# Sample caches cast in DRAM during the prompt's passes, and the samples' attention rebuilt over all heads behind the output pass

## The chip, the cores and the metric

The kernel runs on the 8 cores of one Trainium2 chip as one program: each core has its own share of the prompts (half of a sequence of 8192 tokens, with what it needs of the half before) and 16 of the 128 sample sequences. The metric is the device time of one execution, in microseconds, of the slowest core. The time of before is the median of 3 runs, 3516.34 us (3507.44 to 3516.76).

## What is computed

One layer of a decoder. RMSNorm, one input projection whose columns are split between a convolution head group (gate, depthwise convolution of width 31, LayerNorm, swish) and an attention head group; an output projection and the residual; then a gated FFN with a convolution of width 3. The prompts and the samples (8 new tokens for each of 128 sequences) take the same layer; the samples attend to a cache of the last 2048 keys and values. The attention has three dilated windows, merged by their softmax denominators:

```
N_HEADS = 12; HEAD_DIM = 64; D_ATTN = 768; DEC_BATCH = 128; DEC_SEQ = 8
DILATED_GROUPS = ((128, 1), (512, 4), (2048, 16))

def dilated_group_sample(q, kk, vv, window, dilation):
    T = q.shape[1]
    L = kk.shape[1] - T
    n_neigh = window // dilation
    idx = (L + jnp.arange(T))[:, None] - dilation * jnp.arange(n_neigh + 1)[None, :]
    valid = idx >= 0
    idx = jnp.maximum(idx, 0)
    kg = kk[:, idx]
    vg = vv[:, idx]
    s = jnp.einsum('bthd,btjhd->bthj', q, kg) * SCALE
    s = jnp.where(valid[None, :, None, :], s, NEG_INF)
    return softmax_attend(s, vg, 'bthj,btjhd->bthd')

def dilated_attention_sample(q, k, v, k_buf, v_buf):
    kk = jnp.concatenate([k_buf, k], axis=1)
    vv = jnp.concatenate([v_buf, v], axis=1)
    res = [dilated_group_sample(q, kk, vv, w, d) for (w, d) in DILATED_GROUPS]
    return merge_dilation_groups([r[0] for r in res], [r[1] for r in res], q.dtype)
```

Merging by denominators is the same as one softmax in which a key counts as often as it lies in a window. So the kernel takes exponentials once, multiplies them with a mask of small counts, and divides by the sum.

## The kernel before

The program is a row of stages. Each is one call of `run_block` (L104) with one function for each engine, and ends when all five engines are through; names within a stage are those of tiles (`sb` in SBUF, `ps` in PSUM), and every wait is written out by hand as a semaphore (`S("name").at(key)`).

1. Weights (to 66 us). 2. **Prompt projections**, `p1_*` (L299 to L812), 13 tiles t of 512 tokens (t = 0 has 128): SyncE loads the token blocks `xt` (L754), ACT squares and scales (L432, L448), PE transposes and projects (L323, L340, L347), ACT and DVE evacuate. K, Q, V go to DRAM (`ktd`, `qtd`, `vd`) for the attention. From t = 5 on, DVE runs the convolution's 31 taps (L649, 62 instructions a tile). POOL (`p1_gpsimd`, L704) fills columns of ones, copies the last 30 columns of the gate `glu` for the next tile (L728), and from t = 9 casts K and V.

3. **Sample stage**, 746 to 1309 us, `s_*` (L852 to L1140). First RMSNorm and projections of the 128 sample tokens (tokens `xts`, L1127; mask `smf`, L1125; convolution state `scaS`, L1128), the taps (L1067), LayerNorm, Q and the transposed new keys `KNT`. Then attention: for each of 16 sequences and each of 6 head pairs, PE transposes 12 blocks of 128 cached keys (L929, L931 into `trs[1]`, L936 into `trs[0]`), DVE (L1094) and ACT (L1021) copy them to `KTs`, PE multiplies them with a zero-padded query of 16 columns `Qz` (L945 to L948), ACT takes the exponential (L1026), DVE multiplies with the mask (L1096), and PE adds up values and denominators (L958 to L966). Rows that only the window of stride 16 needs are taken by residue, 8 of each 16 (`KA`, `VA`); the last 512 rows in full (`KB`, `VB`). POOL loads them from `ck` and `cv` (float32) into bfloat16 tiles with 4 casting DMAs for each sequence, two sequences ahead (L1119 to L1122). At the end, the samples' output projection (L974), residual, and a store.

4. **Prompt attention**, `p2_*` (L1213 to L1473), 1309 to 1909 us: 6 head pairs, 49 units each; scores (L1227, L1233), exponential (L1345), values (L1290). POOL's program is only its loads: `KT`, `QT` and five parts of `VW` for each head pair (L1416 to L1425), two head pairs at the start, each later one when the head pair before the last has been read. SyncE moves row sums to DRAM and back (`dend`, `rdend`, `rb`).

5. **Output pass**, `p3_*` (L1484 to L1556), 1909 to 2062 us, streams residual blocks `xr` in (SyncE, L1554) and out (ACT, L1514), with 16 matmuls for each (L1508). 6. Weights of the FFN, FFN (to 3413 us), the samples' FFN (to 3513 us).

Tiles of a stage are freed at its end; the output projection's weights `wouta`, `wouto` live until the end of the output pass.

## Time and profile before

| what | value |
|---|---|
| runs, median (lowest to highest) | 3516.34 us (3507.44 to 3516.76) |
| the profiled execution: its time | 3514.95 us |
| its span, core 6 (all cores 3475.5 to 3513.1) | 3513.1 us |
| PE, DVE, ACT, POOL busy | 2424.0, 1605.6, 1437.0, 394.4 us |
| DMA moved | 347.25 MB |

The profiled execution is one run; times within it are microseconds from the first instruction on core 6. The time of the run is 1.85 us longer than the span. Engines are PE (TensorE), PEld (its weight loads), DVE (VectorE), ACT (ScalarE), POOL (GpSimd), SP (SyncE). "Granted clock" is the TensorE clock as a share of 2.4 GHz, so 0.50 is 1.2 GHz. The DMA share is the mean busy share of the 16 DMA engines of the core. In a wait, "A <- B" says that A sat idle until B was done.

### The profile page before, as it was taken

To read this page: it belongs to the slowest core of one execution; us is meant where nothing else is said; L and a number is where in the kernel's file an instruction comes from. 1 tells how busy PE (TensorE), PEld (TensorE's weight loads), DVE (VectorE), ACT (ScalarE), POOL (GpSimd) and SP (SyncE) were. 2 spreads that over 40 slices of the span, in tenths; PEclk is the share of its full clock that TensorE was granted. 3 is DMA by queue.
4 is the path that set the end of the run, shared out by engine and by line. 5 is a ranking of instruction groups with operands and counts; after the bars stand their busy time and mean duration, and the time that the engine had idled before them with its cause. 6 is when DMAs were issued, how large, how long until landed. Compare 5 with 4: busy or idle time off the path is not lost. (4 is left out here: it accounts for less than half of the span.)

```text
span 3513.1 us, 62971 instructions; the slowest of 8 cores (3475.5 to 3513.1 us)
## 1 busy us (share of the span) xinstructions
PE 2424.0 (69%) x20712; PEld 1555.1 (44%) x20882; DVE 1605.6 (46%) x3195; ACT 1437.0 (41%) x2608; POOL 394.4 (11%) x932
## 2 busy tenths in 40 slices
PE   0977767723555547777786841887888888888876
PEld 0543333313444443344443311665665565565544
DVE  1178878833222212344343311655555455555433
ACT  2755445421111114444553002455544455544432
POOL 0000001110000010000000000222222222222210
PEclk9999888865555558898898965999999999899987
DMA  7432233264999955444413986010000010000000
GB/s 219 154 115 68 71 107 102 92 137 76 166 167 162 163 108 186 129 133 136 136 38 103 320 231 235 7 43 25 25 25 25 31 39 30 25 25 25 27 34 11
DMA packets 128203, 347.25 MB, mean 99 GB/s; under 512 B 27454, under 2 KB 69662, under 8 KB 119084
## 3 DMA queue, kind: packets, MB, share of 16 engines
q0 software_dynamic: 22800, 134.98, 18.2%
q1 hardware_dynamic: 100476, 191.47, 16.6%
q10 hardware_dynamic: 4608, 16.78, 1.3%
q8 instruction: 172, 2.82, 0.3%
q14 instruction: 147, 1.20, 0.1%
HBM read 338.86 MB, written 88.56 MB: 122 GB/s over the span
## 5 line engine op out<-in xcount | busy, mean ns | idle before, releaser
L1689 PE MATMUL pg<-h2T,wg_sb 128*128 128x256 bf16 x2816 | 381.1, 280 | 147.3 <-ACT gbuf L1764 141.2
L1345 ACT ACTIVATE pt<-sc 128x1024 bf16<-128x1024 f32 x288 | 294.8, 1024 | 271.4 <-PE sc L1233 271.3
L649 DVE SCALAR_TENSOR_TENSOR cacc<-glu,caw_sb,cacc 128x512 f32<-128x512 f32 x480 | 368.6, 768 | 46.1 <-DVE cacc L649 0.9
L1693 PE MATMUL pu<-h2T,wu_sb 128*128 128x256 bf16 x2816 | 377.3, 279 | 0.0
L1842 DVE SCALAR_TENSOR_TENSOR gcv<-gbuf,fcw_sb,gcv 128x256 f32<-128x256 f32 x704 | 340.8, 484 | 74.6 <-DVE gcv L1842 0.9
L1689 PEld LDWEIGHTS pg<-h2T,wg_sb 128*128 128x128 bf16 x2816 | 271.9, 100 | 214.3 <-issue 175.0
L1663 PE MATMUL pd<-wd_sb,uT 128*128 128x512 bf16 x1376 | 310.1, 379 | 46.9 <-DVE xm L1805 45.2
L1693 PEld LDWEIGHTS pu<-h2T,wu_sb 128*128 128x128 bf16 x2816 | 281.8, 100 | 38.2
L1290 PE MATMUL ac<-pt,VW 128*128 128x128 bf16 (+3 forms) x2028 | 205.9, 235 | 115.4 <-DVE nd L1391 81.0
L340 PE MATMUL pj<-hT,win_sb 128*128 128x512 bf16 (+1 forms) x1050 | 236.6, 383 | 50.6 <-DVE hT L616 41.3
L1749 ACT ACTIVATE gcv<-gcv 128x256 f32<-128x256 f32 x352 | 146.7, 417 | 273.0 <-DVE gcv L1842 271.5
L1663 PEld LDWEIGHTS pd<-wd_sb,uT 128*128 128x128 bf16 x1408 | 134.3, 98 | 219.1 <-issue 67.5
L1290 PEld LDWEIGHTS ac<-pt,VW 128*128 128x128 bf16 x2028 | 125.5, 100 | 191.4 <-issue 181.0
L347 PE MATMUL pj<-win_sb,hT 128*128 128x512 bf16 (+1 forms) x886 | 191.5, 372 | 11.9 <-DVE lnB L662 9.5
L1838 DVE TENSOR_SCALAR gcv<-gbuf,fcw_sb,fcb_sb 128x256 f32<-128x256 f32 x352 | 143.4, 407 | 121.2 <-POOL gbuf L1876 71.0
L340 PEld LDWEIGHTS pj<-hT,win_sb 128*128 128x128 bf16 x1072 | 106.0, 102 | 179.3 <-issue 70.0
L1227 PE MATMUL sc<-mb,identb 128*128 128x512 bf16 x502 | 167.3, 405 | 21.3 <-DMA QT<-qtd 16.4
L1021 ACT ACTIVATE KTs<-trs 128x512 bf16<-128x512 bf16 x96 | 57.3, 597 | 246.3 <-PE trs L936 246.0
L1094 DVE COPY KTs<-trs 128x1024 bf16<-128x1024 bf16 x96 | 66.4, 691 | 200.4 <-PE trs L931 195.4
L1805 DVE TENSOR_TENSOR xm<-xm,pd 128x512 f32<-128x512 f32 x64 | 44.0, 688 | 234.5 <-PE pd L1663 234.0
L1819 DVE TENSOR_TENSOR uT<-gcv,upsb 128x256 bf16<-128x256 f32 x352 | 147.2, 418 | 6.9 <-ACT gcv L1749 5.7
L1762 ACT ACTIVATE upsb<-pu 128x256 f32<-128x256 f32 x352 | 130.8, 371 | 47.6 <-PE pu L1693 45.3
(270 smaller groups left out, 3605.0 us busy)
## 6 DMA issues: line engine op xcount, KB each, us to landing
xt<-xp SPq DMA_DIRECT2D x49, 512.0 KB, 7.9
KA<-ck POOLq DMA_DIRECT2D x16, 1536.0 KB, 13.2
VA<-cv POOLq DMA_DIRECT2D x16, 1536.0 KB, 24.7
xm<-xmid SPq DMA_DIRECT2D x33, 512.0 KB, 5.3
xr<-xp SPq DMA_DIRECT2D x32, 512.0 KB, 16.2
xmid<-xr ACTq DMA_DIRECT2D x32, 512.0 KB, 9.0
y<-xo SPq DMA_DIRECT2D x32, 512.0 KB, 3.0
vd<-Vst SPq DMA_DIRECT2D x72, 192.0 KB, 2.8
```

The lines of the kernel that those rows point to most:

```text
L340: m = pe.matmul(p[:, 0:width(t)], lhsT, h[:, c, 0:width(t)], start=(c == 0), stop=(c == 7))
L347: m = pe.matmul(p[:, 0:n], hT[t % 2][:, c, 128 * b:128 * b + 128], win_sb[:, c, col0:col0 + n], start=(c == 0), stop=(c == 7))
L649: dve.scalar_tensor_tensor(out=c, in0=g[:, f, k:k + cw(t)], scalar=caw_sb[:, f, k:k + 1], in1=c, op0=ALU.mult, op1=ALU.add).then_inc(*S("t ...
L1227: pe.matmul(s[:, 512 * h:512 * h + nm], identb[:, :], mb[:, 0:nm], start=True, stop=False, skip_group_check=True)
L1290: return pe.matmul(out, vo(par, blk, h), rhs, start=st, stop=True, skip_group_check=True)
L1345: act.activation(out=pt[n % 3][:, :], in_=sc[n % 3][:, :], func=AF.Exp, scale=SCALE).then_inc(*S("exp").done(n))
L1663: m = pe.matmul(pd[:, :], uT[t2 % 2][:, ff, 128 * jcol:128 * jcol + 128], wd_sb[:, ff, 512 * nh:512 * nh + 512], start=(ff == 0), stop=(ff ...
L1689: m = pe.matmul(p[:, 0:256], wg_sb[:, c, ff * 128:(ff + 1) * 128], h[:, c, 0:256], start=(c == 0), stop=(c == 7))
L1693: m = pe.matmul(p[:, 0:256], wu_sb[:, c, ff * 128:(ff + 1) * 128], h[:, c, 0:256], start=(c == 0), stop=(c == 7))
L1749: act.activation(out=gcvs[ff % 4][:, 0:256], in_=gcvs[ff % 4][:, 0:256], func=AF.Silu).then_inc(*S("f_silu").done(n))
L1819: dve.tensor_tensor(out=uT[t2 % 2][:, ff, 0:256], in0=gcvs[ff % 4][:, 0:256], in1=upsbs[ff % 4][:, 0:256], op=ALU.mult).then_inc(*S("f_u") ...
L1842: dve.scalar_tensor_tensor(out=gc[:, 0:256], in0=gb[:, k:k + 256], scalar=fcw_sb[:, ff, k:k + 1], in1=gc[:, 0:256], op0=ALU.mult, op1=ALU. ...
```

## The change

Four new internal DRAM tensors hold each sequence's cached keys and values in bfloat16. Four POOL DMAs for each sequence, `cast_cache`, fill them while other stages run: sequence 0 at the start of the prompt projections, 1 and 2 after the gate of tile 4, then one for each gate up to tile 11 (so 1 to 9), 10 and 11 in the sample stage, 12 to 15 in the prompt attention, whose own loads are issued by ACT instead of POOL. The residue rows are taken of the first 1536 rows alone. The sample stage keeps only projections and convolution; it stores queries, new keys and values and the convolution's result in DRAM. A new stage behind the output pass loads the bfloat16 tiles and works through 32 half-sequences u (even: 768 residue keys; odd: 512 last keys and 8 new ones) with a query tile of 96 columns (12 heads x 8 tokens) that is zero outside a head pair's own rows, so that one group of six matmuls gives the scores of all heads for up to 512 keys. Semaphores whose names begin with d_over_ live across stages. In a cut diff (alike parts of DMA and tile declarations left out):

```diff
+    def cast_cache(pool, s):
+        for src, da, db in ((ck, kad, kbd), (cv, vad, vbd)):
+            pool.dma_start(out=da[s].rearrange("(g q) f -> g q f", q=8), in_=src[s, 0:1536, :].rearrange("(g q) f -> g q f", q=16)[:, 0:8, :]
+                           ).then_inc(*S("d_over_cast").done((s, da.tensor.name), 16))
+            pool.dma_start(out=db[s], in_=src[s, 1536:2048, :]).then_inc(*S("d_over_cast").done((s, db.tensor.name), 16))
...
                     ones(0, False)
                     ones(1, False)
+                    cast_cache(pool, 0)
                     ones(1, True)
...
                     pool.tensor_copy(out=glu[1][:, :, 0:30], in_=gpre[:, :, 2:32]).then_inc(*S("hist").done(4))
+                    cast_cache(pool, 1)
                     for t in range(5, 13):
+                        if t > 5:
+                            w.wait_ge(*S("glu").at((t - 1, 1)))
+                        cast_cache(pool, t - 3)
...
+                    for hp in range(6):
+                        p = pj_take(("Q", hp), "s_ev_act")
+                        for c in range(8):
+                            m = pe.matmul(p[:, 0:128], win_sb[:, c, (4 + hp) * 128:(5 + hp) * 128], hTs[:, c, :], start=(c == 0), stop=(c == 7))
+                        m.then_inc(*S("s_pj_full").done(("Q", hp)))
...
+                    for k, f in [(k, f) for k in range(31) for f in range(2)]:
                         cv_ = caccS[:, f, :].rearrange("p (s t) -> p s t", s=16)
...
+                        if k == 0:
+                            dve.tensor_scalar(out=cv_, in0=gluSF[:, f, :, 0:8], scalar1=caw_sb[:, f, 0:1], scalar2=cab_sb[:, f:f + 1], op0=ALU.mult,
+                                              op1=ALU.add).then_inc(*S("s_tap").done((f, 0)))
+                            continue
+                        w.wait_ge(*S("s_tap").at((f, k - 1)))
+                        dve.scalar_tensor_tensor(out=cv_, in0=gluSF[:, f, :, k:k + 8], scalar=caw_sb[:, f, k:k + 1], in1=cv_, op0=ALU.mult,
+                                                 op1=ALU.add).then_inc(*S("s_tap").done((f, k)))
...
+                    w.wait_ge(*S("s_ev_act").at(("in", 4)))
+                    w.wait_ge(*S("s_ev_dve").at(("in", 5)))
+                    dve.tensor_copy(out=KN[:, :], in_=tmS[:, 1280:2048]).then_inc(*S("s_new").done("k"))
+                    dve.tensor_copy(out=VN[:, :], in_=tmS[:, 2048:2816]).then_inc(*S("s_new").done("v"))
...
+                    w.wait_ge(*S("s_hb").at(0))
+                    for s in (10, 11):
+                        cast_cache(pool, s)
...
-                    sp.dma_start(out=smf[:, :], in_=smaskd[:, :]).then_inc(*S("d_smf").done(0, 16))
+                    sp.dma_start(out=xts[:, :], in_=xs[:, :]).then_inc(*S("d_xs").done(0, 16))
                     sp.dma_start(out=identf[:, :], in_=identd[:, :]).then_inc(*S("d_identf").done(0, 16))
-                    sp.dma_start(out=xts[:, :], in_=xs[:, :]).then_inc(*S("d_xs").done(0, 16))
...
-                    w.wait_ge(*S("s_ev_dve").at(("o", 1)))
-                    sp.dma_start(out=xmid[33 * 128:34 * 128, :], in_=xts[:, :]).then_inc(*S("d_xmids").done("sample", 16))
-                    w.wait_ge(*S("d_xmids").at("sample"))
+                    for hp in range(6):
+                        w.wait_ge(*S("s_ev_act").at(("Q", hp)))
+                    sp.dma_start(out=sqd[:, :, :], in_=QS[:, :, :]).then_inc(*S("d_out_s").done("sqd", 16))
+                    for f in range(2):
+                        w.wait_ge(*S("s_aT").at(f))
+                    sp.dma_start(out=satd[:, :, :], in_=aTs[:, :, :]).then_inc(*S("d_out_s").done("satd", 16))
+                    w.wait_ge(*S("s_new").at("k"))
+                    sp.dma_start(out=skd[:, :], in_=KN[:, :]).then_inc(*S("d_out_s").done("skd", 16))
+                    w.wait_ge(*S("s_new").at("v"))
+                    sp.dma_start(out=svd[:, :], in_=VN[:, :]).then_inc(*S("d_out_s").done("svd", 16))
                     w.wait_ge(*S("d_out_s").total())
...
+                def load(hp):
+                    par = hp % 2
+                    if hp >= 2:
+                        w.wait_ge(*S("pv1").at((hp - 1) * NU - 1))
+                    kq, dv = S("d_kq%d" % par), S("d_v%d" % par)
+                    v = VW[par]
+                    act.dma_start(out=KT[par][:, :], in_=ktd[hp]).then_inc(*kq.done((hp, "k"), 16))
+                    act.dma_start(out=QT[par][:, :], in_=qtd[hp]).then_inc(*kq.done((hp, "q"), 16))
...
+                load(0)
+                load(1)
                 for n, (hp, u) in enumerate(units):
+                    if u == 3 and 1 <= hp < 5:
+                        load(hp + 1)
...
+                for hp in range(4):
+                    if hp > 0:
+                        w.wait_ge(*S("pv1").at(hp * NU - 1))
+                    cast_cache(pool, 12 + hp)
...
+            def a_tensor(pe, w):
+                def turn_keys(u):
+                    s = u // 2
+                    K, name = (KA, "d_KA%d") if u % 2 == 0 else (KB, "d_KB%d")
+                    w.wait_ge(*S(name % (s % 2)).at(s))
+                    for hp in range(6):
+                        if u > 0 or hp > 1:
+                            before = (u, hp - 2) if hp > 1 else (u - 1, hp + 4)
+                            w.wait_ge(*S("KT_act" if hp % 2 else "KT_dve").at(before))
+                        for j, n in chunks(u):
+                            m = pe.transpose(out=tr[hp % 2][:, 128 * j:128 * j + n], in_=K[s % 2][0:n, j, 128 * hp:128 * hp + 128], identity=identb[0:n, 0:n])
...
+                    for c0, c1 in ((0, 512), (512, ncols(u))):
+                        for hp in range(6):
+                            m = pe.matmul(sc[0:NQ, c0:c1], Qz[:, s, hp, :], KTs[u % 3][:, hp, c0:c1], start=(hp == 0), stop=(hp == 5))
+                    m.then_inc(*S("sc_full").done(u))
...
+                        lhsT = pTs[u % 2][0:n, NQ * j:NQ * j + NQ]
+                        pe.matmul(pv[0:NQ, 0:384], lhsT, V[s % 2][0:n, j, 0:384], start=st, stop=True, skip_group_check=True)
+                        pe.matmul(pv[0:NQ, 512:896], lhsT, V[s % 2][0:n, j, 384:768], start=st, stop=True, skip_group_check=True)
+                        m = pe.matmul(pv[0:NQ, 896:897], lhsT, onec[0:n, :], start=False, stop=True, skip_group_check=True)
+                    m.then_inc(*S("pv_full").done(u))
...
+                        m = pe.matmul(po[:, 8 * hp:8 * hp + 8], ons[s % 2][:, 128 * hp:128 * hp + 128], seb[:, :], start=True, stop=True)
...
+                turn_keys(0)
+                turn_keys(1)
+                w.wait_ge(*S("Qz").at("act"))
+                w.wait_ge(*S("Qz").at("dve"))
+                scores(0)
+                for u in range(NS):
+                    if u + 2 < NS:
+                        turn_keys(u + 2)
+                    turn_weights(u)
+                    if u + 1 < NS:
+                        scores(u + 1)
+                    if u % 2 == 0 and u > 0:
+                        pick(u // 2 - 1)
+                    values(u)
+                pick(15)
...
+                def keys(u):
+                    for hp in (1, 3, 5):
+                        w.wait_ge(*S("tr_full").at((u, hp)))
+                        if u >= 3 and hp == 1:
+                            w.wait_ge(*S("sc_full").at(u - 3))
+                        act.activation(out=KTs[u % 3][:, hp, 0:ncols(u)], in_=tr[1][:, 0:ncols(u)], func=AF.Copy).then_inc(*S("KT_act").done((u, hp)))
...
+                    act.activation(out=pts[u % 2][:, 0:ncols(u)], in_=sc[0:NQ, 0:ncols(u)], func=AF.Exp, scale=SCALE).then_inc(*S("exp").done(u))
...
+                for u in range(NS):
+                    cut(u)
+                    if u + 2 < NS:
+                        keys(u + 2, (0,))
+                    if u % 2 == 0 and u > 0:
+                        norm(u // 2 - 1)
+                    if u + 2 < NS:
+                        keys(u + 2, (2, 4))
+                    weights(u)
+                    if u % 2 == 0 and u > 0:
+                        out(u // 2 - 1)
...
+            def a_gpsimd(pool, w):
+                pool.memset(onec[:, :], 1.0)
+                pool.memset(Qz[:, :, :, :].rearrange("p a b c -> p (a b c)"), 0.0).then_inc(*S("Qclear").done(0))
+            def a_sync(sp, w):
+                w.wait_ge(*S("d_over_cast").total())
+                def keys(s):
+                    if s >= 2:
+                        w.wait_ge(*S("tr_full").at((2 * s - 4, 5)))
...
+                sp.dma_start(out=SQ[:, :, :], in_=sqd[:, :, :]).then_inc(*S("d_SQ").done(0, 16))
+                keys(0)
+                for dst, src in ((smf[:, :], smaskd[:, :]), (blf[:, :], blkd[:, :]), (sef[:, :], seld[:, :]), (aTt[:, :, :], satd[:, :, :]),
+                                 (xtt[:, :], xs[:, :])):
+                    sp.dma_start(out=dst, in_=src).then_inc(*S("d_sc").done(src.tensor.name, 16))
+                for s in range(1, 17):
+                    if s < 16:
+                        keys(s)
+                    values(s - 1)
+                w.wait_ge(*S("o_add").at(0))
+                w.wait_ge(*S("o_add").at(1))
```

## Rows read from the trace of the kernel before

**Rows 1.** Span and mean granted clock of the slowest core

```profile
core 6: 3513.1 us, clock 0.828
```

**Rows 2.** Windows: span; PE, PEld, DVE, ACT, POOL busy (x count); granted clock; DMA share; GB/s

```profile
66.00:170.00 104.00, 85.49 (x574) 51.34 (x584) 12.59 (x22) 78.37 (x121) 2.63 (x2) 0.98 0.51 168
170.00:743.00 573.00, 403.55 (x2005) 197.04 (x2042) 455.88 (x670) 289.18 (x388) 39.51 (x42) 0.86 0.27 94
...
836.50:1299.00 462.50, 254.61 (x4896) 224.47 (x4896) 102.38 (x224) 90.40 (x225) 29.74 (x56) 0.50 0.82 144
1321.00:1909.00 588.00, 451.60 (x4570) 242.28 (x4644) 242.35 (x414) 297.20 (x295) 23.02 (x28) 0.89 0.39 117
1920.00:2062.00 142.00, 121.87 (x501) 54.13 (x512) 43.62 (x64) 0.00 (x0) 1.40 (x2) 0.89 0.85 287
```

**Rows 3.** Waits, 836.5 to 1299 us: engine, line, releaser: total us, times, longest

```profile
ACT KTs L1021 <- PE trs L936: 246.0, 91, 4.0
...
PE nums L958 <- DVE pts L1096: 94.4, 96, 2.1
...
PE scs L945 <- ACT KTs L1021: 80.0, 94, 1.3
...
PE trs L929 <- DMA VB<-cv: 29.2, 12, 4.4
```

**Rows 4.** 836.5 to 1299 us: groups of instructions, the timeline, and trs alone (window)

```profile
L1021 ACT ACTIVATE KTs<-trs 128x512 bf16<-128x512 bf16 x96 | 57.3, 597 | 246.3 <-PE trs L936 246.0
...
1294.80 0.26 PE L945 MATMUL scs<-Qz,KTs 128*128 128x16 bf16 x4 [0.84 <-ACT KTs L1021]
...
836.50:1299.00 462.50, 137.63 (x1152) 114.44 (x1152) 66.35 (x96) 57.32 (x96) 0.50 0.82 144
```

**Rows 5.** The projections of the samples: waits, the taps, the timeline

```profile
ACT L979 <- DMA xts<-xs: 15.4, 1, 15.4
...
PE pjs L882 <- DMA scaS<-sca: 8.5, 1, 8.5
...
L1067 DVE SCALAR_TENSOR_TENSOR caccS<-gluSF,caw_sb,caccS x60: 350/351/354, 791.0 to 818.5; 128x128 f32<-128x128 f32 x60
...
746.90 1.38 POOL L1110 MEMSET Qz<- 128x1536 bf16 x1
```

**Rows 6.** DMA issues: size of each, median us to landing

```profile
VW<-vd POOLq DMA_DIRECT2D x6, 1632.0 KB, 27.0
...
smf<-smask SPq DMA_DIRECT2D x1, 768.0 KB, 5.5
...
scaS<-sca SPq DMA_DIRECT2D x1, 480.0 KB, 37.1
...
scfS<-scf SPq DMA_DIRECT2D x1, 352.0 KB, 4.5
```

**Rows 7.** Prompt projections, 66 to 746 us: a group, and a wait of their start

```profile
L649 DVE SCALAR_TENSOR_TENSOR cacc<-glu,caw_sb,cacc 128x512 f32<-128x512 f32 x480 | 368.6, 768 | 46.1 <-DVE cacc L649 0.9
...
ACT L432 <- DMA xt<-xp: 8.5, 1, 8.5
```

**Rows 8.** Prompt attention: waits of its start, issues on POOL (duration ns), the exponential

```profile
PE sc L1227 <- DMA QT<-qtd: 16.4, 1, 16.4
PE ac L1290 <- DMA VW<-vd: 16.0, 1, 16.0
...
L1416 POOL DMA_DIRECT2D KT<-ktd x6: 533/552/569, 1308.9 to 1717.4; - x6
...
L1424 POOL DMA_DIRECT2D VW<-vd x6: 1788/1801/1806, 1312.2 to 1720.8; - x6
...
L1345 ACT ACTIVATE pt<-sc 128x1024 bf16<-128x1024 f32 x288 | 294.8, 1024 | 271.4 <-PE sc L1233 271.3
```

**Rows 9.** Output pass: DMA issues (duration ns min/median/max)

```profile
L1554 SPq DMA_DIRECT2D xr<-xp x32: 327/712/5866, 1913.7 to 2028.1; - x32
L1514 ACTq DMA_DIRECT2D xmid<-xr x32: 325/326/500, 1931.0 to 2057.1; - x32
```

More of the change, by code:

```diff
@@ L75, in retire @@
         self.spare += [(s.sem, s.value) for name, s in self.all.items() if not name.startswith("d_")]
-        self.all = {}
+        self.all = {name: s for name, s in self.all.items() if name.startswith("d_over_")}
+        for s in self.all.values():
+            s.base = s.value
         self.stage += 1
@@ L150, in build_program @@
     flagsd = din("flags", [128, 8])
-    smaskd = din("smask", [128, 16 * 96])
+    smaskd = din("smask", [96, 1288])
+    blkd = din("blk", [96, 768])
+    seld = din("sel", [96, 8])
     y = dout("y", [NMAIN * TT, D])
@@ L905, in s_tensor @@
-                    for hp in range(6):
-                        p = pj_take(("K", hp), "s_ev_act")
-                        if hp < 2:
-                            w.wait_ge(*S("s_Q_act").at(4 + hp))
-                        for c in range(8):
-                            m = pe.matmul(p[:, 0:128], win_sb[:, c, (10 + hp) * 128:(11 + hp) * 128], hTs[:, c, :], start=(c == 0), stop=(c == 7))
-                        m.then_inc(*S("s_pj_full").done(("K", hp)))
-                    w.wait_ge(*S("s_Q_act").at(5))
@@ L2082, in _consts @@
     ident = np.eye(128, dtype=np.float32)
-    sm = np.zeros((128, 16, 96), np.float32)
-    m_ = np.arange(128)
-    for r in range(4):
-        for t in range(8):
-            d4 = ((t % 4) == r) * np.where(t >= 4, m_ >= 1, True)
-            d1 = (4 * m_ + r >= 384 + t)
-            for hh in range(2):
-                sm[:, :, 16 * r + 8 * hh + t] = (d4.astype(np.float32) + d1.astype(np.float32))[:, None]
-    sm[:, :, 64:80] = 1.0
-    for s in range(16):
-        for u in range(8):
-            for t in range(8):
-                mult = float(u <= t) + float(u <= t and (t - u) % 4 == 0) + float(u == t)
-                for hh in range(2):
-                    sm[8 * s + u, s, 80 + 8 * hh + t] = mult
-    return m2, mpre, ident, sm.reshape(128, 16 * 96)
+    t_ = np.tile(np.arange(8), 12)[:, None]
+    p_ = np.arange(128)[None, :]
+    sm = np.zeros((96, 1288), np.float32)
+    for j in range(6):
+        sm[:, 128 * j:128 * j + 128] = (6 * p_ + j) % 8 == t_
+    for r in range(4):
+        d4 = (t_ % 4 == r) & ((t_ < 4) | (p_ >= 1))
+        d1 = 4 * p_ + r >= 384 + t_
+        d16 = (4 * p_ + r) % 16 == t_
+        sm[:, 768 + 128 * r:896 + 128 * r] = d4.astype(np.float32) + d1 + d16
+    u_ = np.arange(8)[None, :]
+    sm[:, 1280:1288] = (u_ <= t_).astype(np.float32) + ((u_ <= t_) & ((t_ - u_) % 4 == 0)) + (u_ == t_)
+    blk = (np.arange(96)[:, None] // 8 == np.arange(768)[None, :] // 64).astype(np.float32)
+    sel = (t_ == u_).astype(np.float32)
+    return m2, mpre, ident, sm, blk, sel
 _NC_CACHE = {}
@@ L2134 @@
         "m2": m2, "mpre": mpre, "ident": ident,
[L2135 removed]
+        "smask": smask, "blk": blk, "sel": sel,
     }
```

367 lines of the change are left out of this document (187 added, 180 removed).

## The prediction

> **What bounds the kernel now.** I looked first at the span of each core: core 6 ends last [rows 1], so all that follows is its. Then busy time stretch by stretch [rows 2], because the change moves work between stages that have different limits. The sample stage runs from 746 to 1309. Its attention alone takes 462.5 us, with PE busy 255 us at the lower clock level, 1.2 GHz (granted 0.50), and DVE and ACT busy 102 and 90. No engine is full, and the DMA share of 0.82 is the nearest to a limit. The waits of that stretch [rows 3] say who sets the pace: ACT waits 246 us for PE's transposes, PE waits 80 us for ACT's copy and 94 us for DVE's masked weights, and only 29 us for a load. So it is a chain. Each of 96 units (16 sequences, 6 head pairs) takes 462.5 / 96 = 4.8 us: 12 transposes, then their copy to SBUF (0.60 us on ACT, DVE beside it) while PE idles 0.84 us [rows 4], small score matmuls, an exponential, a mask, small value matmuls, each waiting for the one before. The projections ahead (746 to 836.5) are a second chain: ACT waits 15.4 us for the tokens, which are issued behind a 768 KB mask, PE 8.5 us for the convolution state, and 62 taps follow on DVE [rows 5].
>
> **Removed from the sample stage.** Attention goes (836.5 to 1299), and the output projection and its store (to 1308.9): -472 us. In the projections: tokens no longer behind the mask, 5.5 us (its landing time [rows 6]); the late state, whose 37.1 us for 480 KB stand beside 4.5 us for a like 352 KB load that had no cast loads around it [rows 6], gives 8 us of PE's wait and brings the taps nearer, another 5; 62 taps taken from the two halves in turn need not wait for the one just before, so they run 0.35 us apart, as long as one lasts, where 60 of them now take from 791.0 to 818.5 [rows 5]: -6. Against that stand four small stores and two copies of 768 columns at the end, +2 us, since they follow LayerNorm. Together -22, from 0 (the casts of sequences 10 and 11 delay the state as the loads do now) to -25. **Sum here: -494.**
>
> **Casts in DRAM.** Each sequence now costs 0.82 x 462.5 / 16 = 23.7 us of all 16 DMA engines for 12 rows per partition, 1536 cache rows of K and of V. The new casts take 1280 rows, so about 20 us each by that row, though they write to DRAM instead of SBUF, which no row shows; 24 us is the upper end. Ten go into the prompt projections, 200 us of engine time against 469 us that are free there (0.49 of 104 and 0.73 of 573 us [rows 2]). After the start that stretch hangs on DVE, busy 456 of 573 us with taps [rows 7], and POOL only queues. The casts are issued in POOL's order before its small copy of the gate history; their issues cost 4 x 0.55 us per cast, as POOL's KT does [rows 8], and the history is needed some tens of us later. At the start, however, ACT works from load to load: it waits 8.5 us for the first block of tokens [rows 7], and the next eight are issued right behind it. POOL issues cast 0 after two small copies, while SyncE is still issuing these. The bounds: nothing, or the whole 20 us of the cast; the nearest row is the state's 37.1 us beside 4.5, which says that a plain load in between keeps a small part of its rate. **+15.**
> The Trainium skill ("DMA: Bandwidth & Descriptors", Queues, rings and completion order) says that an engine takes turns between queue rows, a whole packet at a time. By that rule the blocks would lose half of the engine time while the cast lasts, 10 us; the 37.1 us row agrees in kind and is more.
>
> **Prompt attention.** Its seven loads per head pair move from POOL to ACT's queue. On POOL their issue costs 0.55 us for KT and 1.8 for V's last part [rows 8], some 6 per head pair; ACT's stores in the output pass cost 0.33 [rows 9]. ACT issues all 42 (2 x 7 before the first exponential, where PE waits anyway for data, then 7 at unit 3 of each of head pairs 1 to 4). I take 3 us for each of the four groups in the middle, lower bound 1, upper 40 (below): +12. The start loses 16.4 us to QT and 16.0 to V now [rows 8]; cast 12 queues beside them, 0 to 20, taken +10. Later casts at head-pair starts make the row-sum round trips late, +3. **+25**, from 0 to 60. ACT has room for them: it waits 271 us for scores over the stage [rows 8].
>
> **The new stage.** Per sequence PE passes 7728 columns of K transposes (66 of them), 7728 of scores, 1056 of weight transposes, 8459 of values and 48 to pick heads: 25,019. At the higher clock the output pass did 512 matmuls x 512 columns in 122 us, 0.465 ns a column [rows 2] (501 of the 512 are in the record); at the lower, 1152 transposes x 128 took 137.6 us, 0.93 ns [rows 4]. So 11.6 or 23.3 us. ACT evacuates the odd head pairs from one PSUM tile: 512 columns take 0.597 us and 1024 take 1.024 [rows 4, 8], so a column more is 0.83 ns, 768 columns are 0.81 us and 520 are 0.60. With six transposes (0.36), and 0.3 us for the two handovers (the 0.84 us that PE idles over a copy of 0.60 [rows 4] leave 0.24), the six head pairs of the first half take 3 x 1.5 = 4.4 us and those of the second 3 x 1.2 = 3.5, where PE's work is 3.6. The other 17,291 columns take 8.0 us: 15.9 a sequence, 17 with the waits for mask and weight copies that the order of the work does not cover. DVE's own work is about 7 us. Loads are 3.93 MB; the output pass moved 287 GB/s at a share of 0.85 [rows 2], 13.7 us: just hidden. Fill: stage boundary 3, clearing 9216 columns of Qz at 1.377 / 1536 each, 8.3 [rows 5], its 12 copies and two key turns, 10: 22. Tail with 16 matmuls and a store 8. **22 + 16 x 17 + 8 = +302, say 300**, from 270 to 430.
>
> **Sum:** 3513.1 - 494 + 15 + 25 + 300 = 3359; the execution's time lay 1.9 above its span: 3361. It was 1.4 us under the median of the runs shown, so **3362**.
>
> **Rivals.**
> *The lower clock in the new stage.* The attention of before never left 1.2 GHz, and half of its PE time was transposes. For: 77 of 140 instructions in the new stage transpose. Against: PE would be busy over 0.85 of the time at the lower level, more than in the prompt projections (404 of 573 us at 0.86) [rows 2], which also transpose. By 0.93 ns the sequence takes 16.1 + 5.5 + 4.2 = 25.8, without the 1 us of cover some 8 more than 17: +128, 3490. The Trainium skill ("TensorE: Matmul & The Clock Gate", Part 4: PE-mode transpose) says that the full clock doesn't engage for transposes, which speaks for this rival; the 0.50 of the old attention agrees. Chance 0.17.
> *Slower: ACT held by its loads.* The longest part of V is 1632 KB in runs of 384 bytes, 4352 of them [rows 6]. SyncE's issue of xr took 5.87 us at most against 0.33 at least [rows 9]: an issue can stand until its queue has room. If ACT stands for the landing of its own group (27 us for one part of V [rows 6], with cast packets between, 40 to 45) at unit 3 of four head pairs, PE runs out of weights: 4 x 43 + 20 more at the start = +190, 3550. It becomes slower than before from 39 us per group. Against: the xr median is 0.71. Chance 0.08.
> *The casts contend more.* +30 to 60 in the prompt stages: 3410. For: the state's row [rows 6]. Against: DVE leads the one stage and PE the other, not loads. Chance 0.14.
> *The new stage waits for loads or doesn't overlap.* At the rate of the old attention, 144 GB/s at a share of 0.82 and so 176 if full [rows 2], 3.93 MB need 22.3 us a sequence: 3450. Against: those were casts, and these are plain loads. Chance 0.13.
>
> **How the numbers follow.** The forecast has 0.48: own range 3305 to 3400 (attention period 15 to 19, start costs at their ends). The range 3300 to 3490 takes in the third and fourth rival and the lower clock. About 0.3%, 10 us, is what a measurement of this kernel can tell from no change. Slower is the ACT rival, 0.08, plus 0.01 for several costs together; within it 0.03; faster 0.88.
>
> **What would show it.** Right: sample stage of about 70 us; prompt attention under 620 us with ACT's issues under 2 us each; a stage of about 300 us behind the output pass, granted clock over 0.8 there, PE's waits for ACT's KTs copies ahead of waits for DMA. Wrong: clock 0.5 there; ACT issues of tens of us; xt or KA leading the waits.

## The result: slower, and the profile after

The changed kernel took 3627.59 us (median of 4 runs, 3586.51 to 3726.03). Against the kernel before it was **1.0241 times** as long, 95% interval 1.0154 to 1.0328: slower, where 0.956 was forecast (that it is slower is clear, whether by more than 2% is not). (Ratios here compare undisturbed executions; in others the cores of a die run at a lower clock, and the medians of single kernels hold some of these.) The profiled execution took 3609.9 us; core 6 was again the slowest, with a span of 3608.4. So core 6 is compared with core 6, 3608.4 - 3513.1 = +95.3 us.

Stages of core 6, each from its first DMA issue to that of the next stage:

| stage | before | after | change | forecast |
|---|---|---|---|---|
| weights | 65.7 | 69.2 | +3.5 | 0 |
| prompt projections | 681.1 | 789.7 | +108.6 | +15 |
| sample stage | 562.1 | 85.2 | -476.9 | -494 |
| prompt attention | 601.2 | 777.9 | +176.7 | +25 |
| output pass | 150.1 | 142.1 | -8.0 | 0 |
| new stage | - | 289.4 | +289.4 | +300 |
| FFN and the rest | 1452.9 | 1454.9 | +2.0 | 0 |

The two large terms of the sum, what the samples' attention gives back and what the new stage takes, came out within 20 us each. The loss lies in the two stages that were only to lend their DMA time. The output pass takes 134 to 150 us on the eight cores before and 136 to 145 after, so its 8 us are within what the cores differ by anyway. The windows of the kernel after, columns as in [rows 2]:

```profile
72.00:240.00 168.00, 114.45 (x785) 67.84 (x799) 32.20 (x94) 103.61 (x157) 4.95 (x8) 0.89 0.63 155
240.00:400.00 160.00, 72.61 (x344) 34.67 (x349) 72.65 (x107) 47.42 (x66) 8.43 (x19) 0.75 1.00 139
400.00:858.00 458.00, 305.10 (x1453) 146.73 (x1479) 364.27 (x492) 215.91 (x286) 47.16 (x57) 0.84 0.58 136
858.00:944.00 86.00, 22.08 (x121) 13.66 (x122) 24.36 (x86) 14.01 (x25) 3.97 (x8) 0.58 0.89 127
944.00:1724.00 780.00, 452.59 (x4574) 242.34 (x4650) 243.04 (x414) 297.31 (x301) 7.96 (x16) 0.78 0.46 112
1724.00:1864.00 140.00, 119.66 (x513) 53.98 (x522) 44.91 (x66) 0.00 (x0) 0.00 (x0) 0.95 0.91 304
1880.00:2130.00 250.00, 215.25 (x2117) 158.12 (x2117) 93.87 (x226) 86.90 (x123) 0.00 (x0) 0.97 0.69 245
```

To be seen against [rows 2]: the prompt attention does the same work (PE 452.59 busy, 451.60 before) in 780 us instead of 588, so PE waits; between 240 and 400 us the DMA share is 1.00 and PE is busy 73 of 160 us. The new stage runs at a granted clock of 0.97, so nearly all of it at 2.4 GHz.

**Prompt projections.** Waits from 66 to 858 us, kernel after:

```profile
ACT QTst L476 <- DMA qtd<-QTst: 76.6, 1, 76.6
...
ACT junk L453 <- DMA xt<-xp: 35.0, 3, 18.4
```

In the same stage SyncE's timeline, 250 to 400 us (start, duration, issue):

```profile
263.79 0.38 SPq L797 DMA_DIRECT2D qtd<-QTst  x1
283.35 103.85 SPq L823 DMA_DIRECT2D vd<-Vst  x6
387.31 3.49 SPq L780 DMA_DIRECT2D xt<-xp  x4
```

DMA queues and issues of that stretch (packets, MB, share of the 16 engines; KB, median us to landing; q0 is POOL's queue, q1 SyncE's):

```profile
q0 software_dynamic: 3200, 39.32, 38.3%
q1 hardware_dynamic: 41738, 70.88, 28.7%
...
kad<-ck POOLq DMA_DIRECT2D x10, 1152.0 KB, 16.7
...
vbd<-cv POOLq DMA_DIRECT2D x10, 768.0 KB, 38.0
```

The casts of sequences 1, 2 and 3 are all issued between 240 and 246 us. Behind them the store of Q of tile 5, issued at 263.8, lands 131.5 us later (3.7 us at best), ACT waits 76.6 us for its buffer, and the six stores of V hold SyncE for 103.9 us at their issue. The median store of Q lands after 10.4 us, and in the kernel before all eight took 3.7 to 4.4. It is a matter of packets: over the stage those of q0 are 39.32 MB / 3200 = 12.3 KB and take 0.38 x 792 x 16 / 3200 = 1.5 us each, those of q1 are 1.7 KB and take 0.09 us. From 260 to 380 us, while the store waits, the two queues send the same number of packets:

```profile
q0 software_dynamic: 1051, 12.80, 95.9%
q1 hardware_dynamic: 1050, 1.05, 3.1%
```

So the engines take one of each in turn, and the stores get 3.1% of the engines' time and 1.05 MB in 120 us. By the row of the whole stage a cast took 0.38 x 792 / 10 = 30 us of all engines, not 20.

Up to the gate of tile 4, ahead of the three casts, core 6 lost 34 us: DVE writes that gate 139.9 us from the stage's start, before at 106.0. POOL's copy of its last columns, "the gate copy" from here on, follows at 170.7, before at 133.9 (+37), because POOL first waits until the store of V of tile 4 has landed. On the eight cores the gate copy is 22 to 40 us later than before. From it to the end of the stage, the changed kernel takes 606 to 619 us and the kernel before 546 to 548.

**Prompt attention.** Waits, kernel after:

```profile
ACT pt L1255 <- issue: 184.9, 4, 55.1
...
PE ac L1179 <- ACT pt L1255: 167.9, 6, 49.7
...
DVE OTs L1273 <- DMA rb<-rdend: 99.4, 27, 28.0
...
PE sc L1116 <- DMA QT<-qtd: 68.5, 1, 68.5
ACT L1255 <- issue: 21.1, 1, 21.1
```

ACT's timeline at head pair 1 (the group of loads at unit 3, then the next exponentials):

```profile
1111.78 0.33 ACTq L1231 DMA_DIRECT2D KT<-ktd  x1
...
1114.67 0.72 ACTq L1237 DMA_DIRECT2D VW<-vd  x1
...
1115.62 43.05 ACTq L1239 DMA_DIRECT2D VW<-vd  x1
1158.70 11.53 ACTq L1240 DMA_DIRECT2D VW<-vd  x1
1170.44 2.85 ACT L1255 ACTIVATE pt<-sc 128x1024 bf16<-128x1024 f32 x3 [54.85 <-issue]
```

Against [rows 8]: there POOL issued the same V load in 1.80 us. Here one instruction holds ACT for 43.05 us and the next for 11.53, and the exponential behind them comes 54.85 us late. The groups at head pairs 2 and 3 are alike (41.99 + 12.49 and 39.47 + 12.16 us); that at head pair 4, which has no cast beside it, stands 11.41 + 11.43. Together they make the 184.9 us of "issue" ahead of pt, and PE waits 167.9 us for these exponentials. SyncE's round trips of the row sums are late too (rb, 99.4 us in all, hidden in part), and QT at the start by 68.5 us instead of 16.4.

**New stage.** Groups, 1870 to 2145 us:

```profile
L1583 ACT ACTIVATE KTs<-trk 128x768 bf16<-128x768 bf16 (+1 forms) x96 | 67.9, 707 | 118.5 <-PE trk L1507 118.5
L1518 PE MATMUL sc<-KTs,Qz 128*96 128x512 bf16 (+2 forms) x384 | 66.0, 320 | 0.0
...
L1507 PE MATMUL trk<-identb,KA 128*128 128x128 bf16 x576 | 44.4, 224 | 41.2 <-DVE KTs L1612 28.5 <-DMA KA<-kad 12.3
```

Its period is close to 16 us ((286.5 - 22 - 8) / 16, with the fill and tail of the prediction), with ACT's copies 0.71 us on average, where 0.81 and 0.60 were worked out. What PE waits for in this stretch:

```profile
PE trk L1507 <- DVE KTs L1612: 33.8, 48, 7.9
...
PE trk L1507 <- ACT KTs L1583: 4.2, 17, 0.5
```

### The profile page after: what moved, and what is told of

It is laid out like the page before. It is cut to its first block and busy times, and to the rows that moved or that the text cites. A ratio compares the mean times of both kernels' runs of the same rounds, so it can differ in the third digit from the quotient of the medians.

```text
span 3608.4 us, 57255 instructions; the slowest of 8 cores (3521.6 to 3608.4 us)
## 1 busy us (share of the span) xinstructions
PE 2384.8 (66%) x18007; PEld 1490.2 (41%) x18178; DVE 1597.6 (44%) x3213; ACT 1437.2 (40%) x2518; POOL 364.9 (10%) x890
## 5 line engine op out<-in xcount | busy, mean ns | idle before, releaser
L1255 ACT ACTIVATE pt<-sc 128x1024 bf16<-128x1024 f32 x288 | 293.9, 1024 | 367.1 <-issue 184.9
L1179 PE MATMUL ac<-pt,VW 128*128 128x128 bf16 (+3 forms) x2028 | 203.7, 234 | 271.1 <-ACT pt L1255 167.9
L368 PE MATMUL pj<-win_sb,hT 128*128 128x512 bf16 (+1 forms) x886 | 191.6, 372 | 79.9 <-ACT QTst L476 68.1
L1301 DVE COPY nd<-ac 128x512 f32<-128x512 f32 x96 | 95.7, 1075 | 309.6 <-PE ac L1179 309.4
L1116 PE MATMUL sc<-mb,identb 128*128 128x512 bf16 x501 | 166.8, 404 | 73.6 <-DMA QT<-qtd 68.5
L368 PEld LDWEIGHTS pj<-win_sb,hT 128*128 128x128 bf16 x912 | 92.9, 104 | 166.9 <-issue 100.1
## 6 DMA issues: line engine op xcount, KB each, us to landing
xr<-xp SPq DMA_DIRECT2D x32, 512.0 KB, 16.4
```

The costliest lines, as they stand in the source:

```text
L368: m = pe.matmul(p[:, 0:n], hT[t % 2][:, c, 128 * b:128 * b + 128], win_sb[:, c, col0:col0 + n], start=(c == 0), stop=(c == 7))
L1116: pe.matmul(s[:, 512 * h:512 * h + nm], identb[:, :], mb[:, 0:nm], start=True, stop=False, skip_group_check=True)
L1179: return pe.matmul(out, vo(par, blk, h), rhs, start=st, stop=True, skip_group_check=True)
L1255: act.activation(out=pt[n % 3][:, :], in_=sc[n % 3][:, :], func=AF.Exp, scale=SCALE).then_inc(*S("exp").done(n))
```

## The experiments

Each kernel ran on the same chip as the kernel before, next to it. Stage lengths are of the profiled execution, on all eight cores where a range is given. With casts beside them the two cores of a pair (0 and 1, 2 and 3, ...) come apart (see the last section), so kernels with casts are compared by ranges and averages over the eight.

### e1: the loads of the prompt attention back on POOL

```diff
-                load(0)          # act.dma_start, in p2_scalar
-                load(1)
+                load(0)          # pool.dma_start, in p2_gpsimd
+                load(1)
+                cast_cache(pool, 12)
+                for hp in range(2, 6):
+                    load(hp)
+                    if hp < 5:
+                        cast_cache(pool, 11 + hp)
```

> The loads of the prompt attention go back from ACT's queue to POOL's, each group ahead of the cast of its head pair; all else is as in the changed kernel. Theory 1 (ACT stands at the issue of its long V load, 42 us in a row, while a cast shares the DMA engines, and PE runs out of weights): the prompt attention falls from 780 us to 610 to 640, the whole time by 140 to 170 us. Theory 2 (the casts starve whatever the stage loads and the round trips of its row sums, whoever issues): it stays above 700 us, the whole time falls by less than 80.

Measured: ratio to before 0.9795 (0.9716 to 0.9874), profiled 3448.66 us. The prompt attention took 607 to 636 us on the eight cores (743 to 778 in the changed kernel); the prompt projections still 761 to 784. POOL issues the long V load in 1.8 us each time. Theory 1 holds: the choice of queue, with the loads ahead of the casts in it, is worth some 160 us, 142 of them in the stage itself on average, and makes the difference between slower and faster than before.

### e2: no casts in the prompt attention

The last four sequences read the copies of the first four, so their outputs are those of other caches.

```diff
-                for hp in range(4):
-                    if hp > 0:
-                        w.wait_ge(*S("pv1").at(hp * NU - 1))
-                    cast_cache(pool, 12 + hp)
```

> The casts of sequences 12 to 15 are left out, and the new stage reads the copies of sequences 0 to 3 in their place; ACT keeps the loads. Theory 1 (ACT stands because cast packets take turns with its packets): the issue of the long V load takes 1 to 3 us each time, not 42, and the prompt attention 595 to 615 us, the time falls by 165 to 185 us. Theory 3 (ACT's queue holds no more than so many descriptors, and stands for any load of 4352 runs): the issue stays at 30 to 42 us and the time falls by less than 40 us.

Measured: profiled 3479.05 us (3609.9 in the changed kernel), its span 3477.5 us (core 1), prompt attention 644 to 656 us. ACT's waits there, and one of its groups of loads:

```profile
ACT pt L1255 <- issue: 97.7, 4, 25.2
```

```profile
1068.11 1.02 ACT L1255 ACTIVATE pt<-sc 128x1024 bf16<-128x1024 f32 x1 [0.56 <-PE sc L1122]
...
1072.82 13.04 ACTq L1239 DMA_DIRECT2D VW<-vd  x1
1085.89 11.90 ACTq L1240 DMA_DIRECT2D VW<-vd  x1
```

Neither theory as it was stated: without a single cast ACT still stands 13.04 + 11.90 us at the last two loads of a group, 25 us, four times. A cast beside the group raises that to 55. The stage is longer than in e1, which has all its casts, so ACT's queue costs more than the casts do. The reading that fits both: the queue takes only a part of the group at once, and ACT stands until the rest fits; how long depends on how fast the engines drain it.

### e7: only the short runs off ACT's queue

```diff
-   act.dma_start(out=v[:, C1:CE, :], ...)      # 4352 runs of 384 bytes
-   act.dma_start(out=v[:, CE, :], ...)
+   pool.dma_start(out=v[:, C1:CE, :], ...)     # ahead of the cast
+   pool.dma_start(out=v[:, CE, :], ...)
```

> The changed kernel, but of each group of seven loads only the last two (the V load of 4352 runs of 384 bytes, and the one behind it) are issued by POOL, ahead of the cast; ACT keeps five. Theory 3 (ACT's queue takes only so many descriptors, and the runs of 384 bytes are most of them; the casts merely make it drain more slowly): ACT's five issues take under 5 us a group, it no longer stands 55 us, and the prompt attention falls from 780 to 610 to 640 us. Rival (any load beside a cast holds ACT): ACT still stands 20 us or more a group, and the stage stays above 680 us.

Measured: ratio 1.0062 (1.0008 to 1.0116), core 0 of the profile. ACT's timeline at the start and at head pair 1, and its waits:

```profile
949.02 32.36 ACTq L1232 DMA_DIRECT2D KT<-ktd  x1
...
985.56 12.05 ACTq L1234 DMA_DIRECT2D VW<-vd  x1
...
998.46 17.39 ACTq L1238 DMA_DIRECT2D VW<-vd  x1
...
1102.11 0.33 ACTq L1232 DMA_DIRECT2D KT<-ktd  x1
...
1103.66 1.35 ACTq L1236 DMA_DIRECT2D VW<-vd  x1
1105.04 0.73 ACTq L1238 DMA_DIRECT2D VW<-vd  x1
```

```profile
ACT pt L1254 <- PE sc L1122: 317.8, 276, 33.8
ACT L1254 <- issue: 94.1, 1, 94.1
```

At head pairs 1 to 4 the mechanism is as theory 3 says: 0.3 to 2.2 us an issue, beside a cast, and no exponential waits for an issue any more. But the two groups that are issued back to back at the start still fill the queue (32.36, 12.05, 17.39 us; the first exponential waits 94.1, of which the issues are 69), and the stage takes 696 to 716 us, not 610 to 640, so that in its length the rival came nearer. Most of the rest lies at this start: PE waits 48 us for QT and 52 for V.

### e3: the casts of the prompt projections one by one

```diff
                     ones(1, True)
+                    cast_cache(pool, 1)
                     ones(0, True)
-                    cast_cache(pool, 1)
-                        cast_cache(pool, t - 3)
+                        if t != 6:
+                            cast_cache(pool, {5: 2, 7: 3, 8: 4, 9: 5}.get(t, t - 3))
+                            if (t, b) == (9, 1):
+                                cast_cache(pool, 6)
```

> The casts of sequences 1 to 9 in the prompt projections are issued singly, 28 to 70 us apart, not three at once at 240 us; the same ten casts. Theory 4 (three casts in a row hold SyncE's stores of Q and V for 131 us, and ACT waits 77 us for the buffer): the prompt projections fall from 786 to 710 to 725 us, the time by 60 to 75 us. Rival (each cast costs its DMA time wherever it lies): they fall by less than 25 us.

Measured: ratio 1.0067 (1.0039 to 1.0094), about 60 us under the changed kernel; no store of Q takes over 22.7 us to land. The prompt projections take 719 to 743 us, where the changed kernel has 761 to 790, 46 less on average. Theory 4 holds in the main, but the stage misses its 710 to 725 on half of the cores: cast 1 now goes out 128 to 142 us into the stage, ahead of the gate copy. The gate of tile 4 itself is no later (128 to 139 us, 128 to 140 in the changed kernel), but POOL waits longer for the store of V ahead of the gate copy, which comes at 171 to 192 us instead of 155 to 171.

### e4: the same casts in runs of one row

A run is a stretch that lies together in DRAM.

```diff
-   out=da[s].rearrange("(g q) f -> g q f", q=8), in_=src[s, 0:1536, :].rearrange("(g q) f -> g q f", q=16)[:, 0:8, :]
+   out=da[s].rearrange("(g q) f -> q g f", q=8), in_=src[s, 0:1536, :].rearrange("(g q) f -> q g f", q=16)[0:8, :, :]
-   out=db[s], in_=src[s, 1536:2048, :]
+   out=db[s].rearrange("(g q) f -> q g f", q=16), in_=src[s, 1536:2048, :].rearrange("(g q) f -> q g f", q=16)
```

> The same casts at the same places, but with one cache row (1536 bytes written) as a run instead of 8 or 16 rows. Theory 5 (an engine takes turns between queues packet by packet, so that a 12 or 24 KB cast packet of 1.6 to 3.3 us goes between any two small packets of a store or load): stores and loads beside a cast get half of the engine time; qtd's landing at the three casts falls from 131 us to below 90, ACT's standing from 42 us to below 15, the time by 80 to 180 us. Rival (the engines' time is simply full): no change beyond 20 us, or slower if small runs cast slower.

Measured: ratio 1.0089 (1.0042 to 1.0137), about 50 us under the changed kernel where 80 to 180 were expected. Core 6, DMA of the prompt projections:

```profile
q0 software_dynamic: 41600, 39.39, 46.1%
q1 hardware_dynamic: 41328, 69.82, 35.3%
```

The window behind the three casts, and its DMA queues:

```profile
240.00:280.00 40.00, 28.29 (x121) 12.99 (x123) 31.30 (x45) 20.69 (x28) 0.00 (x0) 0.84 1.04 151
```

```profile
q0 software_dynamic: 2640, 3.01, 75.1%
q1 hardware_dynamic: 1542, 2.98, 28.2%
```

The same bytes now go as 41,600 packets instead of 3200. The engines are as full as before (share 1.04, against 1.00 from 240 to 400 us in the changed kernel) and a cast takes no less of them (0.461 x 688 / 10 = 32 us), but SyncE's queue now gets 28.2% of their time instead of 3.1%. The store of Q lands after 25 to 34 us at most on the eight cores instead of 116 to 132, and the stage takes 693 to 719 us, 69 less on average than in the changed kernel and 27 more than in the kernel before. So theory 5 holds for the stores, and the rival is out: it is the size of the packets in the other queue that hurts a store, not the load on the engines. It has a price: POOL, which never stood at a cast in the changed kernel, stands 125.9 us at the third of the three casts. ACT's standing in the prompt attention did not fall below 15 us as expected; it barely changes (26 us in the median for the V load and 55 us for a group on core 0; 740 to 791 us for the stage), which is what e2 and e7 explain.

### b1 and b2: both cures, and all three

Edits: those of e1 and e4 (b1); of e1, e3 and e4 (b2).

> Both at once: casts with one cache row as a run, at their places in the changed kernel, and the loads of the prompt attention on POOL ahead of the casts. If the two costs are separate (theory 1 and theory 5), the savings add: prompt projections 690 to 710 us, prompt attention 600 to 620, the whole 3335 to 3370 us, 0.95 to 0.96 of the kernel before. Rival (the small runs, which cast more slowly, now reach into the prompt attention): it stays above 640 us and the whole above 3390.

> As b1, with the casts of the prompt projections issued singly as in e3. If the row runs already cure what three casts in a row do, there is nothing left to gain: within 10 us of b1. If both ails are separate, 15 to 30 us faster than b1.

Measured: b1 0.9643 (0.9601 to 0.9686), b2 0.9643 (0.9611 to 0.9675). b1's medians are 3391 us against 3509. The savings add in the main (prompt projections 695 to 717, prompt attention 597 to 630), 20 us short of what was expected, with the sample stage at 78 to 89. b2 is the same within its interval, and its parts say why: its gate copy comes at 153 to 176 us, in b1 at 141 to 153, and what is gained behind it is lost there. The row runs had already cured most of what three casts in a row do.

### e5: what the hidden casts still cost

Only the casts of sequences 10 and 11 are left; all sequences read these two copies.

```diff
-   cast_cache(pool, 0)
-   cast_cache(pool, 1) ... cast_cache(pool, t - 3)
-   cast_cache(pool, 12) ... cast_cache(pool, 11 + hp)
-   in_=kad[s].rearrange(...)
+   in_=kad[10 + s % 2].rearrange(...)
```

> As b1, but 14 of the 16 casts are left out (only those of sequences 10 and 11 in the sample stage stay), and all 16 sequences read the copies of these two. This prices what hidden casts still cost in b1. Theory (row-run casts at these places cost the start of the prompt projections and little else): 10 to 30 us faster than b1, prompt projections 680 us. Rival (they are wholly hidden): within 8 us of b1.

Measured: 0.9497 (0.9471 to 0.9522), 1.5% or 50 us below b1: more than either side expected. The prompt projections take 676 to 680 us, the prompt attention 590 to 610, and the sample stage still 88 to 90 with its two casts. So fourteen hidden casts cost some 50 us in b1, and the two in the sample stage some 30.

### e6: no casts at the start and in the sample stage

The changed kernel, sequences 0, 10 and 11 reading the copies of sequence 1.

```diff
-   cast_cache(pool, 0)
-                    for s in (10, 11):
-                        cast_cache(pool, s)
-   in_=kad[s].rearrange(...)
+   in_=kad[1 if s in (0, 10, 11) else s].rearrange(...)
```

> The changed kernel without the casts of sequence 0 (start of the prompt projections) and of 10 and 11 (sample stage); the new stage reads the copies of sequence 1 in their place. Theory 6 (cast 0 makes the blocks of tokens late, casts 10 and 11 the convolution state and tokens): the time up to the gate of tile 4 falls from 168 to 135 us, the sample stage from 85 to 57 to 62 us, 55 to 60 us in all. Rival (a single cast is hidden, the start is slow for another reason): less than 15 us off the start.

Measured: the gate copy of tile 4 at 131 to 145 us from the start of the stage on the eight cores (155 to 171 in the changed kernel), the sample stage 57 us: both as theory 6 says. But the ratio is 1.0163 (1.0082 to 1.0245), and the slowest span 3577.1, only 31 us less: the prompt attention took 765 to 794 us, some 20 more than in the changed kernel. ACT stands longer at its loads there, 180 to 208 us in all ahead of pt on the eight cores against 152 to 185; why it does is open.

### b3: cast at the load, no copies in DRAM

```diff
+   pool.dma_start(out=KA[s % 2][:, :, :], in_=ck[s, 0:1536, :].rearrange("(g q) f -> g q f", q=16)[:, 0:8, :])
+   return [(j, 96) for j in range(8)] if u % 2 == 0 else [(j, 128) for j in range(4)] + [(4, 8)]
-   cast_cache(...)      # all 16
```

> No copies in DRAM: the new stage's POOL loads the float32 caches with casting DMAs straight into its tiles (keys of 96 groups by 8 residues in place of 128 by 6), and the loads of the prompt attention are on POOL. Nothing is cast beside other stages. By the old attention's DMA row 1280 cache rows of K and V take 19.7 us of all engines, so the new stage is bound by its loads: 20 to 21 us a sequence, 350 to 370 us, prompt projections 680, sample projections 60 to 65, prompt attention 600: 3370 to 3395 us. Rival (the casting loads can't keep all engines busy, as their share of 0.82 in the old attention says): 24 us a sequence, 410 to 430 us, 3430 to 3450.

Measured: 0.9704 (0.9675 to 0.9733), 3409 us. The new stage's window on core 0:

```profile
1560.00:1830.00 270.00, 201.60 (x1802) 143.79 (x1802) 71.19 (x172) 67.62 (x99) 40.64 (x74) 0.78 1.02 174
```

Its DMA share is 1.02, and its clock 0.78 where the new stage of the changed kernel has 0.97. The stage takes 393 to 398 us, 23 a sequence: between the two expectations. The share decides between their reasons: the casting loads do keep all engines busy, so the rival's reason is out, and the price was too low. The old attention's row, 0.82 x 462.5 us, holds the loads of 14 sequences and not 16, as POOL had issued the first two before it; so 1280 rows cost 0.82 x 462.5 / 14 x 1280 / 1536 = 22.6 us, not 19.7. All else is as cheap as it can be (on core 0 prompt projections 679 us, sample stage 60, prompt attention 606). So hiding the casts behind other stages saves 100 us in the new stage (395 against some 290), and even in b1 most of that is paid back elsewhere: almost a draw.

### b4 and b5: where the three costly casts could go

b4 is b1 with casts 0, 10 and 11 in tiles 9 to 11 of the prompt projections; b5 is b1 with casts 10 and 11 behind the last load of the prompt attention.

```diff
+                            if b == 1 and t < 12:           # b4
+                                cast_cache(pool, {9: 0, 10: 10, 11: 11}[t])
+                    for c in ((11 + hp,) if hp < 5 else (10, 11)):   # b5
+                        cast_cache(pool, c)
```

> As b1 (row runs, loads of the prompt attention on POOL), with the casts of sequences 0, 10 and 11 moved from the start of the prompt projections and from the sample stage into tiles 9, 10 and 11 of the prompt projections. If single casts there cost 3 to 4 us each: sample stage 57 to 60 us, start 10 to 15 us earlier, the three casts give 10 back: 3350 to 3370 us, 20 to 40 below b1. Rival (the projections, with twelve casts, pay in full for each): no faster than b1 by more than 10 us.

> As b1, with the casts of sequences 10 and 11 moved from the sample stage behind the last load of the prompt attention (head pair 5 has some 97 us and no loads to wait for). Theory (a cast costs what it makes late: two beside the sample stage's short chain cost 30 us, two beside the last head pair only the row sums' round trips, up to 5 us each): sample stage 57 to 60 us, prompt attention 5 to 12 us longer, the whole 15 to 25 us below b1, 3365 to 3380. Rival (each cast costs its share wherever it lies): within 8 us of b1.

Measured: b4 0.9687 (0.9596 to 0.9778), b5 0.9633 (0.9610 to 0.9657). In b5 the sample stage falls to 57 us, as expected, 26 less on average, and the prompt attention rises by 31 (627 to 663): the rival holds. In b4 the gate copy comes 15 us earlier and the sample stage is 26 us shorter, but the prompt projections as a whole are 50 us longer (744 to 770): its rival holds too. POOL's and PE's waits on core 6 in b4 say how:

```profile
POOL vbd L200 <- issue: 135.3, 1, 135.3
...
POOL kbd L200 <- issue: 91.8, 1, 91.8
POOL vad L198 <- issue: 68.1, 1, 68.1
```

```profile
PE tr L377 <- POOL Kb L764: 104.8, 6, 60.4
```

and the same two of b1:

```profile
POOL vbd L200 <- issue: 131.3, 1, 131.3
POOL vad L198 <- issue: 33.9, 1, 33.9
```

```profile
PE tr L377 <- POOL Kb L765: 15.0, 5, 7.6
```

POOL stands at the issue of a cast, as ACT did at its loads. The longest stand, at the third of the three casts in a row, is in b1 as well, ahead of tile 9, from which on POOL copies for PE. What b4 adds are 91.8 and 68.1 us from tile 9 on: POOL's copies for PE's transposes (Kb) queue behind that, and PE waits 104.8 us. In the changed kernel, with large runs and the same three casts in a row, POOL never stood; so this comes with the small runs when casts lie close together.

## Why the prediction was wrong, step by step

**What bounds the kernel, and the removed part.** The reading of a latency chain in the old attention and its price held: -477 of -494. The 17 us that are missing are the two casts in the sample stage: the prediction let them cost nothing at the likeliest (0 to -25 was its range for that part), and e6 and b5, without them, have 57 us for 85.

**Casts in the prompt projections, +15, measured +108.6.** Three things failed. The duration of a cast, taken from DRAM-to-SBUF rows as 20 us with 24 as the upper end, was 30; and the row itself was misread, as it holds 14 sequences' loads, which makes 22.6 (b3 measured 23; the prediction's own fourth rival has 22.3 for the same bytes). The step "that stretch hangs on DVE and POOL only queues" looked at engines and loads, and passed over SyncE's stores, whose buffers ACT refills: 469 us free of 677 says nothing on how long one store can wait. And the start, which was priced at 15 with 20 as its upper bound, cost 37 us on core 6 and 22 to 40 on the eight (e6 confirms it: the gate copy at 131 to 145 with no cast 0). The 60 to 72 us behind the gate copy are in the main the three casts in a row: issued one by one (e3) they give back 46 of the stage's time on average. The Trainium skill ("DMA: Bandwidth & Descriptors", Queues, rings and completion order), cited in the prediction, says that an engine alternates between queue rows packet by packet. The trace agrees: 1051 packets of one queue and 1050 of the other in 120 us. But the estimate made there, half of the engine time to each, holds for packets of like size alone. With packets of 12.2 KB against 1.0 KB in that stretch the stores got 3.1%; with small runs, 28.2%.

**Loads on ACT, +12 of the +25, measured +177 with the rest.** This is the rival with a chance of 0.08: ACT held by its loads, 55 us a group beside a cast where 43 were put down, and slower than before as that rival says from 39 us. The step that failed is the 3 us a group; issues of tens of us are the sign that the prediction itself had named. The clue stood in [rows 9], an issue of 5.87 us against 0.33, and in the count of 4352 runs; it was weighed down because the median of those issues was 0.71. But a median over loads of 512 KB in large runs says nothing on a group with thousands of short ones. e1 shows the cause (-160 us), e2 and e7 its two parts: the queue's room, 25 us a group with nothing beside it, and a cast, 30 more.

**The new stage, 300, measured 289.4.** The size was right, and the lower-clock rival did not come: 0.97 with 77 of 140 instructions transposing. What leads was right only in part. The prediction had ACT's copies in the lead, and as a sign of it PE's waits for them; PE waited 33.8 us for DVE's copies of the other tile and 4.2 for ACT's, and was busy 215 of 250 us, 13.8 a sequence where 11.6 was worked out. So some of the agreement is luck: PE's work was underestimated, and its waits for ACT overestimated. The rule of the Trainium skill ("TensorE: Matmul & The Clock Gate", Part 4: PE-mode transpose) is that full clock doesn't engage for transposes. The trace speaks against it for transposes that alternate with matmuls. The rival, worked out from rows, had put such a clock at 128 us.

**Chances.** Loads and casts were costed as independent small sums with 0.88 on faster; yet both rest on the same resource, and they failed together. Of the two, the loads decide: put right alone (e1) they bring 0.9795, while with the casts alone put right (e3, e4) it stays at 1.0067 and 1.0089.

## What to carry to other kernels

In this kernel a DMA engine's free time was not free for a small transfer while the other queue sent large packets: cast or copy in the background in runs about as small as those of the foreground, and put the price on the store that must land, not on the share. Do not issue a load of thousands of short runs from ACT when it has work queued behind it: here the issue lasted 11 to 43 us, and the price of one issue from another load said nothing on it. Background work in short runs, issued close together, held its own engine too (POOL, up to 135 us), so look at what stands behind it there. And before you divide a window's DMA time by a number of transfers, count the transfers that lie in it.

## What was not expected of the hardware

- An issue on ACT's queue stood 43.05 us for 1632 KB in 4352 runs beside a cast, 13.04 us with none, and 11.41 us at the changed kernel's own last group, which has no cast beside it. POOL issued the same load in 1.8 us, ahead of its casts (e1), but stood up to 135.3 us at a cast's part in runs of one row.
- Two queues of very different packet sizes sent 1051 and 1050 packets in 120 us; by time they had 95.9 and 3.1% of the engines.
- A DRAM-to-DRAM cast that reads 7.86 MB took 30 us of all 16 engines in packets of 12.3 KB on average and 32 in 13 times as many: the small ones cost hardly more. From DRAM to SBUF the same cast took 23 us (b3).
- Beside casts, neighbouring cores (0 and 1, 2 and 3, ...) come apart: in b1 the gate copy is 141 to 144 us after the start of the stage on the one of each pair that started it first, and 150 to 153 on the other. Before, all eight lay between 131 and 134. What the two share was not tested.
